# Feed-forward layers of a streaming encoder: copies ahead of high parts, the mean's products one row into the second unit, and a group's last gate in halves

**Profiler page.** How to read it: one execution, slowest core, us unless ns; L and a number is a source line. 1 busy time by engine, 2 the same in 40 slices (tenths; PEclk the granted TensorE clock), 3 DMA queues, 4 the chain that set the end, 5 groups by cost and what they waited for, 6 DMA issues and landing times.

```text
span 2349.6 us, 49786 instructions
## 1 busy us (share of the span) xinstructions
PE 2300.7 (98%) x20579; PEld 2264.5 (96%) x20579; DVE 1721.3 (73%) x2569; ACT 1138.6 (48%) x1743; POOL 13.3 (1%) x50
## 2 busy tenths in 40 slices
PE   8999999999999999999999999999999999999998
PEld 8999999998999999999999999999999989999997
DVE  7767876788577567686867767876888867767875
ACT  6434444576355445343435434444677755434442
POOL 1000000000000000000000000000000000000000
PEclk9999999999999999999999999999999999999999
DMA  4333333332422233333333333332222223323331
GB/s 147 85 95 101 91 97 86 93 118 74 120 71 70 68 90 90 91 97 102 91 87 93 90 90 102 91 97 82 73 75 61 67 73 94 95 83 101 97 91 57
DMA packets 397772, 209.91 MB, mean 89 GB/s; under 512 B 11679, under 2 KB 393750, under 8 KB 397558
## 3 DMA queue, kind: packets, MB, share of 16 engines
q1 hardware_dynamic: 392166, 203.17, 30.4%
q10 hardware_dynamic: 5392, 3.72, 0.5%
HBM read 201.41 MB, written 5.45 MB: 88 GB/s over the span
## 4 chain that ended last, share of the span: by engine, by line
PE 71%; DVE 12%; ACT 6%; DVEq 6%; issue 3%; ACTq 1%; DMA 0%; SPq 0%
PE PM L2501 7%; PE PM L2503 7%; PE PM L2502 7%; PE PD L2417 7%; PE PD L2422 6%; PE PD L2423 6%; PE PD L2421 6%; PE PD L2418 6%; PE PD L2424 6%; PE PD L2503 3%; PE PD L2501 3%; PE PD L2502 3%; DVE wlo L1426 2%; ACT whi L619 1%; DVEq L1572 1%
## 5 line engine op out<-in xcount | busy, mean ns | idle before, releaser
L619 ACT ACTIVATE whi<-raw 128x1024 fp32r<-128x1024 f32 (+3 forms) x236 | 234.3, 993 | 362.4 <-PE PD L2424 356.4
L1426 DVE TENSOR_TENSOR wlo<-raw,whi 128x1024 fp32r<-128x1024 f32 (+3 forms) x238 | 273.5, 1149 | 87.1 <-ACT whi L619 65.3
L2417 PE MATMUL PD<-XB,whi 128*128 128x288 f32 x856 | 262.4, 307 | 4.8 <-DVE wlo L1426 4.5
L2422 PE MATMUL PD<-XB,whi 128*128 128x288 f32 x856 | 252.2, 295 | 0.0
L2423 PE MATMUL PD<-XB,wlo 128*128 128x288 f32 x856 | 252.0, 294 | 0.0
L2421 PE MATMUL PD<-XB,whi 128*128 128x256 f32 x856 | 241.2, 282 | 0.3 <-DVE XB L1464 0.3
L2418 PE MATMUL PD<-XB,whi 128*128 128x256 f32 x856 | 239.7, 280 | 0.0
L2424 PE MATMUL PD<-XB,wlo 128*128 128x256 f32 x856 | 237.5, 278 | 0.0
L2417 PE MATMUL PD<-AB,whi 128*128 128x288 f32 x704 | 209.8, 298 | 5.6 <-ACT AB L722 4.6
L2501 PE MATMUL PM<-XT,WH 128*128 128x272 f32 x720 | 208.3, 289 | 4.7 <-ACT PM L698 3.3
L2503 PE MATMUL PM<-XT,WL 128*128 128x272 f32 x720 | 208.2, 289 | 0.0
(11 more groups left out here) (500 smaller groups left out, 6590.1 us busy)
## 6 DMA issues: line engine op xcount, KB each, us to landing
raw<-in_ffn_w_down SPq DMA_DIRECT2D x64, 512.0 KB, 3.8
V<-in_ffn_w_gu SPq DMA_DIRECT2D x60, 512.0 KB, 4.0
V<-in_ffn_w_gu SPq DMA_DIRECT2D x120, 256.0 KB, 4.5
raw<-in_ab_w_in SPq DMA_DIRECT2D x44, 512.0 KB, 3.9
raw<-in_ffn_w_gu SPq DMA_DIRECT2D x32, 512.0 KB, 3.9
raw<-in_c_w_in SPq DMA_DIRECT2D x32, 512.0 KB, 4.1
raw<-in_ffn_w_down SPq DMA_DIRECT2D x32, 384.0 KB, 3.3
VF<-in_ffn_w_gu SPq DMA_DIRECT2D x12, 512.0 KB, 4.8
```

Of the source, the lines that this page charges most:

```text
L619: A(whi[ps % 2][:, 0:k, :], raw[ps % 4][:, 0:k, :], ACT.Copy).then_inc(S["hi_ready"], 1)
L1426: TT(wlo[u % 2][:, 0:k, :], raw[u % 4][:, 0:k, :], whi[u % 2][:, 0:k, :].bitcast(F), ALU.subtract).then_inc(S["lo_ready"], 1)
L2417: mm(front, hi, x[:, 0, r, 0:FRONT], start=first, stop=False)
L2422: mm(front, hi, x[:, 1, r, 0:FRONT], start=False, stop=False)
```

**Starting point.**

- time, median of 3 (lowest, highest): 2352.0 us (2350.32, 2352.34)
- profiled execution, its time and span: 2351.26 us, 2349.6 us
- TensorE busy: 2300.7 us (98%)
- VectorE, ScalarE busy: 1721.3 us (73%), 1138.6 us (48%)
- granted TensorE clock: 0.997
- DMA: 209.91 MB, mean 89 GB/s
- low part of three plain blocks (line 1537): 1.76 us each
- low part of `T3` (line 1603): 1.29 us each
- first product of the mean in the fourth feed-forward layer (line 2472): starts at 1961.10 us

**Reference program.**

```python
def rms_norm(x, w):
    xf = x.astype(F32)
    y = xf * lax.rsqrt(jnp.mean(xf * xf, axis=-1, keepdims=True) + EPS)
    return (y * w.astype(F32)).astype(x.dtype)

def swiglu(x, w_gu, w_down):                  # 1024 -> 2 x 2816 -> 1024
    gate, up = jnp.split(x @ w_gu, 2, axis=-1)
    return (jax.nn.silu(gate) * up) @ w_down

def trunk(...):
    for l in range(DEPTH):                    # DEPTH = 2
        h = h + 0.5 * swiglu(rms_norm(h, p['norm_ffn1'][l]), p['ffn1_w_gu'][l], p['ffn1_w_down'][l])
        u = rms_norm(h, p['norm_mix'][l])
        ...                                   # the mixer, added to h
        h = h + 0.5 * swiglu(rms_norm(h, p['norm_ffn2'][l]), p['ffn2_w_gu'][l], p['ffn2_w_down'][l])
    y = rms_norm(h, p['norm_final'])
```

**Modification.** At the beginning of a group's pairs, ScalarE copies the first pair's results before it makes high parts, and VectorE makes the plain low parts before those of `T3`. The mean's products stand after one row of the layer's second unit and not after three. For a group's last pair, the split of the down weights moves ahead of the gate's second half, and Silu and the product with the up half are done in two halves, each behind its own semaphore. Two semaphores of other stages (`dt_log`, `ya_scaled`) are folded into neighbours to make room for the two new ones.

```diff
             def silu(k, b):
                 ...
+            def last_silu(n, s):
+                act.wait_ge(S["front_scaled"], n + 1)
+                A(TG[:, s % 2, 0:HT], TG[:, s % 2, 0:HT], ACT.Silu).then_inc(S["front_silu"], 1)
+                act.wait_ge(S["gate_scaled"], hidden_of(s) + 1)
+                A(TG[:, s % 2, HT:T], TG[:, s % 2, HT:T], ACT.Silu).then_inc(S["silu_done"], 1)
...
                 # ScalarE, one group
+                    p1_copy(s0)
                     if g == 0:
                         t3_highs(f)
-                    p1_copy(s0)
                     u2_copy(s0)
-                    sum_hi(s0 + 1)
                     for s in ss:
                         u3_copy(s)
-                        if s > s0:
+                        if s == s0:
+                            sum_hi(s0 + 1)
+                        else:
                             act_hi(hidden_of(s - 1), slot_of(s - 1))
...
-                        silu(hidden_of(s), s % 2)
                         if s < last:
+                            silu(hidden_of(s), s % 2)
                             u2_copy(s + 1)
-                        if s + 2 > last:
-                            hi(u0 + s + 1 - last, 0, nf)
+                        else:
+                            hi(u0 + 1, 0, nf)
+                            last_silu(len(GROUPS) * f + g, s)
+                        if s == last - 1:
+                            hi(u0, 0, nf)
...
+            def last_activation(n, s):
+                k = hidden_of(s)
+                dve.wait_ge(S["front_silu"], n + 1)
+                dve.wait_ge(S["product_done"], product_at[s, 4])
+                dve.wait_ge(S["ah_ready"], k)
+                TT(AV[:, 0:HT], bank(s, "sum"), TG[:, s % 2, 0:HT], ALU.mult)
+                dve.wait_ge(S["silu_done"], k + 1)
+                TT(AV[:, HT:T], UR[:, :], TG[:, s % 2, HT:T], ALU.mult)
+                dve.drain().then_inc(S["act_made"], 1)
...
                 # VectorE, one group
+                    plain_lo(s0 + 1)
                     if g == 0:
                         t3_lows(f)
-                    plain_lo(s0 + 1)
                     diff_lo(s0 + 1)
                     gate_front(s0)
                     last_sums(s0 + 1)
-                    sum_lo(s0 + 1)
                     for s in ss:
-                        if s > s0:
+                        if s == s0:
+                            up_rear(s)
+                            sum_lo(s0 + 1)
+                        else:
                             activation(s - 1)
                         if s + 2 <= last:
                             diffs(s + 2)
                             sums(s + 2)
-                        up_rear(s)
+                        if s > s0:
+                            up_rear(s)
...
                         if s < last:
                             gate_front(s + 1)
+                        else:
+                            lo(u0 + 1)
+                        if s == last - 1:
+                            dve.drain().then_inc(S["front_scaled"], 1)
                         gate_rear(s)
-                        if s + 2 > last:
-                            lo(u0 + s + 1 - last)
+                        if s == last - 1:
+                            lo(u0)
...
-                    activation(last)
+                    last_activation(len(GROUPS) * f + g, last)
                     act_lo(hidden_of(last), slot_of(last))
...
                 # TensorE, the plain units
                 if after_first:
-                    unit_rows(u0 + 1, 0, 3, k, x)
+                    unit_rows(u0 + 1, 0, 1, k, x)
                     after_first()
-                    unit_rows(u0 + 1, 3, k, k, x)
+                    unit_rows(u0 + 1, 1, k, k, x)
```

More of the change, by code:

```diff
@@ L328, in build @@
             lowrank_landed late_rows lb_exp small_landed masks_made row_placed first_tap conv_ready xc_ready z_scaled sz_ready
-            dt_in dt_exp dt_plus dt_log dt_turned dt_made cum_made rows_psum rows_copied last_rows last_copied last_stored y_summed dct_psum b_turned bt_ready end_diff end_exp cb_psum cb_masked rows_stored lms_landed lm_landed ep_landed lms_ready st_turned lms_masked lm_exp ep_ready
+            dt_in dt_exp dt_plus dt_turned dt_made cum_made rows_psum rows_copied last_rows last_copied last_stored y_summed dct_psum b_turned bt_ready end_diff end_exp cb_psum cb_masked rows_stored lms_landed lm_landed ep_landed lms_ready st_turned lms_masked lm_exp ep_ready
             x_turned xd_made bx_psum hs_ready lm_ready y_psum y_read y_gated y_squared y_mean y_rstd
@@ L333, in build @@
             kv_psum s_ready o_psum o_copied o_mean o_rstd o_scaled oh_ready head_out s0_landed sp_stored ss_stored
-            g_scaled gs_ready go_made goh_ready gol_ready squares_added gate_weights_landed step_exp yt_psum yt_copied early_rows first_rows rows_late yf_ready y_col y_rs y_scaled ya_scaled
-            pair_high pair_low pair_sums product_done pair_copied c22_made parts_high parts_made""".split()
+            g_scaled gs_ready go_made goh_ready gol_ready squares_added gate_weights_landed step_exp yt_psum yt_copied early_rows first_rows rows_late yf_ready y_col y_rs y_scaled
+            pair_high pair_low pair_sums product_done pair_copied c22_made parts_high parts_made front_scaled front_silu""".split()
         S = {n: sem(n) for n in names}
@@ L844, in last_outs @@
                 act.wait_ge(S["y_rs"], 1)
-                A(yout[:, 3, :], yout[:, 3, :], ACT.Copy, scale=YRS[:, 3:4]).then_inc(S["ya_scaled"], 1)
-                act.wait_ge(S["ya_scaled"], 1)
+                A(yout[:, 3, :], yout[:, 3, :], ACT.Copy, scale=YRS[:, 3:4]).then_inc(S["y_rs"], 1)
+                act.wait_ge(S["y_rs"], 2)
                 act.dma_start(o["y_p"][0, 3 * CH:4 * CH, :], yout[:, 3, :]).then_inc(y_stored, 16)
@@ L925, in dt_log @@
                 act.wait_ge(S["dt_plus"], 1)
-                A(LG, U, ACT.Ln).then_inc(S["dt_log"], 1)
+                A(LG, U, ACT.Ln).then_inc(S["dt_exp"], 1)
             def first_tap(k):
@@ L1810, in dt_softplus @@
             def dt_softplus():
-                dve.wait_ge(S["dt_log"], 1)
+                dve.wait_ge(S["dt_exp"], 2)
                 TT(LG, LG, EQ, ALU.add)
```

**Forecast.** TensorE, busy 98% of the span, was taken as the bound, so only its waits could be won back. Group ends 10, block beginnings 4.5 and mean 1.3 gave about 16 us: 2336 us, range 2331 to 2343.

**Outcome.**

| | before | after |
|---|---|---|
| time, median of 4 (lowest, highest) | 2352.17 us (2350.32, 2355.11) | 2328.86 us (2327.99, 2329.77) |
| profiled execution, its time and span | 2351.26 us, 2349.6 us | 2329.77 us, 2327.9 us |
| TensorE busy | 2300.7 us | 2296.2 us |
| VectorE, ScalarE busy | 1721.3 us, 1138.6 us | 1720.1 us, 1140.7 us |
| granted TensorE clock | 0.997 | 0.997 |

The ratio is 0.99 with a 95% interval of 0.9885 to 0.9916: 23.3 us faster, where 16 were forecast. No engine has less to do: TensorE runs the same 20,579 products, and its busy time fell by 4.5 us only, so most of the gain is idle time that is gone.

A forecast was written before the change was run, and what follows sets the result against it.

The forecast's parts named there:

- TensorE's waits are the bound, and what is won there stays: Whole kernel: TensorE is busy 98% of the span, only its own waits can be won back, and most of the gain stays.
- The group ends at 10 us: Last gate of each hidden group: waits of 7.5 us, plus 16 x 0.2, minus 0.5, gained by splitting the weight first.
- the 16 of the sum: Whole change: group ends 10, block beginnings 4.5 and mean 1.3, about 16 us gained.
- The copies between PSUM banks at a block's beginning, at 4.5 us: Block beginnings: copy waits of 3.3 and 1.3 us, with restarts some 6; about 4.5 us gained after a new wait.
- a new wait of the seventh product: Block beginnings: the 1.76 us low part now precedes the low parts this product needs, costing up to 0.4 us per layer.
- The mean's products two rows earlier: Second and third layers: reciprocal root starts 1.5 us sooner, removing a 0.85 us wait for low weights; about 2 us gained.
- a loss of 0.7 in the fourth: Fourth layer's mean: TensorE waits 1.5 us for the last sum of squares and wins the later 0.85 back.
- The way to the slow side: Twelve groups: low weights delay the last gate's rear half over a microsecond; with mean and seventh-product stalls, about 2360 us.

**Why the prediction was right in kind and too small.**

**The main cause.** The kernel is 23.3 us faster mainly because the split of the second down weight into its high and low part no longer stands between a hidden group's last gate and the product of that gate with the up half, for which TensorE waits. In the kernel before it stood there, as in the first group of the second layer (ScalarE, then VectorE):

```profile
967.33 0.66 ACT L717 ACTIVATE TG<-TG 128x544 f32<-128x544 f32 x1 [2.97 <-DVEq L1562]
967.90 1.04 ACT L619 ACTIVATE whi<-raw 128x1024 fp32r<-128x1024 f32 x1
```

```profile
968.97 1.23 DVE L1426 TENSOR_TENSOR wlo<-raw,whi 128x1024 fp32r<-128x1024 f32 x1 [1.70 <-ACT whi L619]
970.12 0.43 DVE L1570 TENSOR_TENSOR AV<-PM,TG 128x272 f32<-128x272 f32 x1
```

The gate (line 717) was done at 967.99, but VectorE sat idle until the weight's high part was made, made the low part, and began the product (line 1570) only at 970.12. With the changed group ends alone (the weight split ahead of the gate's rear half, the gate in two halves) the kernel was 12.2 us faster (2351.22 to 2339.06 us). By the starts of TensorE's products, each laid beside the same product in the trace of the kernel before, the twelve group ends gained 14.2 us. With the split ahead but the gate in one piece, and the rest of the change in place, the time was 2328.87 us against 2328.86 with the whole change, so on top of the order the halves are worth next to nothing (0.6 us by the starts; halves without the order were not run). Copies and low parts in their new order at the beginning of the blocks alone brought 5.5 us, the earlier mean alone 2.8.

**TensorE's waits are the bound, and what is won there stays: right.** All 24 printed waits that the forecast named for the group ends and the copies are gone, and the starts behind them moved up by as much or more. The three parts run separately add up to 20.5 us by the medians and 23.9 by the starts at the places of each, against 23.3 and 24.1 together.

**The group ends at 10 us, sized as the printed waits and about 0.2 us more for each: wrong, 14.2 us.** This is the step that failed. Sixteen printed waits of 7.5 us in all were taken, and 0.2 us was added to each. But a wait is printed from the modelled end of the product before, and products overlap, so that a late start can leave too little idle time to be printed at all. The eight groups of eight hidden tiles, whose down units have eight rows, have such a place. Before, the last row of the down unit begins like this (timeline of TensorE in the kernel before, second layer):

```profile
971.27 0.28 PE L2424 MATMUL PD<-AB,wlo 128*128 128x256 f32 x1
971.67 0.40 PE L2417 MATMUL PD<-AB,whi 128*128 128x288 f32 x1
971.90 0.28 PE L2418 MATMUL PD<-AB,whi 128*128 128x256 f32 x1
972.43 0.39 PE L2421 MATMUL PD<-AB,whi 128*128 128x256 f32 x1 [0.24 <-DVE AB L1577]
```

The second of these starts 0.40 us after the first instead of 0.12, and the 0.12 us of idle time between the end of the first (971.55) and this start are not printed. The high part of the last product came late here as well: ScalarE was done with it at 971.62. The fourth starts 0.53 us after the third, and only 0.24 is printed. After the change the same products stand so:

```profile
962.86 0.28 PE L2453 MATMUL PD<-AB,wlo 128*128 128x256 f32 x1
962.98 0.30 PE L2446 MATMUL PD<-AB,whi 128*128 128x288 f32 x1
963.11 0.28 PE L2447 MATMUL PD<-AB,whi 128*128 128x256 f32 x1
963.23 0.28 PE L2450 MATMUL PD<-AB,whi 128*128 128x256 f32 x1
```

From the first start to the last it is 0.37 us instead of 1.16. With the step behind a late product, which was 0.1 us longer than usual, an eight-row group gave 0.89 us, where the forecast had 0.24 + 0.2: eight times that difference is 3.6 us, nearly all of the 4.2 by which the term was short. The four six-row groups gave 1.76 us each, close to the 1.8 that 1.16 + 0.24 + 2 x 0.2 makes. This overlap is told in the Trainium skill's page "TensorE: Matmul & The Clock Gate", in "Step-by-step: what each phase is for": a product's drain overlaps the fill of the next. The trace agrees: products of 0.28 us start every 0.12 us.

The other two terms were short as well, so that 24.1 us by the starts (23.3 by the medians) stand against the 16 of the sum.

**The copies between PSUM banks at a block's beginning, at 4.5 us: too small, 6.6 us alone and 7.0 in the whole change by the starts.** The sixth and the fourth product, which wait for the copies, gave 6.6 us, as forecast (some 6). The forecast missed the third product, which waited for VectorE's sum (line 1553) behind the sums' low part. It lost 0.32 us in each layer, 1.3 us in all, and again no idle time was printed (VectorE, then TensorE, kernel before):

```profile
935.34 0.43 DVE L1553 TENSOR_TENSOR UR<-PM,US 128x272 f32<-128x272 f32 x1
```

```profile
935.54 0.29 PE L2503 MATMUL PD<-XB,WL 128*128 128x272 f32 x1
935.91 0.36 PE L2501 MATMUL PM<-XB,WH 128*128 128x272 f32 x1
```

And it allowed up to 0.4 us in each layer for a new wait of the seventh product behind the low part of 1.76 us that now comes first: that wait came, for the reason given, and cost 0.03, 0.29, 0.22 and 0.30 us.

**The mean's products two rows earlier, at about 2 us in two layers and a loss of 0.7 in the fourth, 1.3 in all: right in kind for two layers, less than half of the measured 3.0 us, and the loss did not come.** The mean did wait for the sum of squares in the fourth layer, at a cost of 1.5 us. But behind the mean each layer had three late units and not one (1.09, some 0.2 and some 0.2 us), so the layers 2 and 3 gained 3.0 us together and the fourth came out even. VectorE makes the low weights one after the other from one list, and with only the mean moved all three delays went, so the late start in one unit seems to have been carried into the next two; the forecast counted the one wait that is printed.

**The way to the slow side, that the low weight now ahead of the gate's rear half holds the gate up by over a microsecond in all twelve groups: it did not come.** In the six-row groups the low weight was ready before the gate could begin (in the traced one at 1069.04, and the gate began at 1069.38, released by TensorE). In the eight-row groups it did stand in the way, but for some 0.2 us: in the first of the second layer the product that the gate needs ended at 957.86, and the gate began at 958.08, right behind the low weight. TensorE lost nothing by it: the products at that group's end stand at their usual spacing (the rows from 962.86 on). The page "PSUM — Partial Sum Buffer" of the Trainium skill says in "Engine vs sequencer instructions" that the queues of ScalarE and VectorE are strict first in, first out; this case agrees, since moving one pair of instructions up in both lists, with no work removed, won 13.6 of the 14.2 us.

**What to carry to other kernels.**

On an engine that is 98% busy with pipelined instructions, measure a wait from start to start of the products against their normal spacing, not by the idle time that is printed: here 0.24 us printed stood for 0.5, and losses of 0.3 us were not printed at all. Where a chain over two in-order engines ends in a late operand, look first for work in their lists that could stand earlier because its own inputs are long there; it brought 13.6 of the group ends' 14.2 us, and cutting the chain's links in halves on top brought 0.6 us. Before moving a product up, look when its input ends in each place where the code runs: the mean's input was there for the earlier place in two layers, and 1.5 us too late for it in a third.

**What the runs showed of the hardware.**

In the middle of each of the two profiled executions TensorE's clock dropped once from 2.4 to 1.2 GHz behind a longer wait, but not at the same one. Stretches of six us around the second mean of a mixer (after a wait of 2.26 us) and around the output projection (after 2.71 us), kernel before; the columns are stretch, length, busy times of the engines, then the granted clock:

```profile
586.00:592.00 6.00, 5.21 (x24) 4.18 (x25) 3.51 (x6) 2.11 (x4) 0.00 (x0) 0.72 0.30 87
1908.00:1914.00 6.00, 5.10 (x40) 5.10 (x41) 4.16 (x8) 0.47 (x2) 0.00 (x0) 1.00 0.18 63
```

The same two places after, behind waits of 2.19 and 2.38 us:

```profile
582.00:588.00 6.00, 5.07 (x37) 4.59 (x38) 3.84 (x6) 2.88 (x6) 0.00 (x0) 1.00 0.30 87
1891.00:1897.00 6.00, 5.21 (x29) 5.21 (x30) 4.06 (x8) 0.68 (x3) 0.00 (x0) 0.72 0.18 63
```

At 0.72 some 3.4 of the 6 us ran at the lower level (it is half of the higher, so 0.28 x 6 x 2), where the product behind one of 256 columns started 0.21 us later instead of 0.12. By that each drop cost up to 1.7 us (half of 3.4); by the starts of the same products in the two traces it was 1.6 and 1.5 us, so it nearly cancels in the comparison. But a difference of that size between two single traces, at such a place, says nothing of a change. At the output projection a wait of 2.38 us met the drop after, where the longer one of 2.71 had met none before, so the length of a wait alone did not decide. The other runs bear this out: with only the mean moved the profiled execution met no drop, behind waits of 2.21 and 2.46 us at these two places, and with the whole change but the gate in one piece it met one at both, behind 2.26 and 2.19 us. Why the one and not the other was not tried.
